# Rounding the forget gate's weights behind the fourth K0/V0 step instead of ahead of the first

### Which function is being tuned?

```python
def reference(x, c, w_ada, b_ada, g_mix, w_in, b_f, ...):     # x: 1 x 512 x 2048, float32
    c_act = jax.nn.silu(c)
    mod = c_act @ w_ada + b_ada                               # 2048 x 12288
    shift1, scale1, gate1, shift2, scale2, gate2 = jnp.split(mod, 6, axis=-1)
    h = modulate(rms_norm(x, g_mix), shift1, scale1)
    proj = h @ w_in                                           # q, k, v, f_logit (8 columns), u_g, v_g
    attn = forgetting_attention(rms_norm(q), rms_norm(k), v, f_logit + b_f)
    sgu = chunked_spatial_gating(gelu(u_g), gelu(v_g), g_sgu, w_s, b_s)
    x = x + gate1 * (concatenate([attn, sgu]) @ w_out)
    h2 = modulate(rms_norm(x, g_ffn), shift2, scale2)
    return x + gate2 * (jnp.square(relu(h2 @ w_ff1)) @ w_ff2)
```

### What does the change do?

ScalarE's wait for the four small loads and its rounding of `wf` are moved from ahead of the loop over the units to behind the fourth unit of the KV stage. On VectorE, the scaling of `gq` and the difference of `wf` move from behind the ada unit ("scale1", 4) to behind ("scale1", 14). What is computed stays the same.

```diff
@@ -646,9 +646,6 @@
                 x_stats(b)
             for b in range(NB):
                 x_copies(b)
-            act.wait_ge(small_loaded, 64)
-            act.activation(wf[:, :, 0:H], wf_raw[:, :, :], ACT.Copy).then_inc(wf_rounded, 1)
-
             for s, unit in enumerate(PLAN):
                 if unit[0] != "w":
                     continue
@@ -656,6 +653,9 @@
                 if name == "KV":
                     h_highs(u)
                 round_unit(s, name, u)
+                if (name, u) == ("KV", 3):
+                    act.wait_ge(small_loaded, 64)
+                    act.activation(wf[:, :, 0:H], wf_raw[:, :, :], ACT.Copy).then_inc(wf_rounded, 1)
                 if (name, u) == ("Q0", 1):
                     values_out(0)
                     keys_out(0, (0, 1))
@@ -983,7 +983,7 @@
                     ada_unit(s, m, t)
                     if m == "scale1" and t % 2 == 1:
                         mod_group(t // 2)
-                    if (m, t) == ("scale1", KU):
+                    if (m, t) == ("scale1", KC - 2):
                         dve.tensor_scalar(gq_scaled[:, :], vecs[:, V_GQ:V_GQ + 1], float(P) ** -0.5, None,
                                           ALU.mult).then_inc(gq_ready, 1)
                         dve.wait_ge(wf_rounded, 1)
```

### Where does the old version spend its time?

One profiled execution on the slowest core, in us unless ns is written; L12 is line 12 of the kernel. 1 busy time (PEld: TensorE's weight loads), 2 busy tenths in 40 slices (PEclk: granted clock), 3 DMA queues, 4 the chain that ended last, 5 costly groups with the idle time before them and its releaser, 6 DMA issues.

```text
span 787.5 us, 7585 instructions; the slowest of 8 cores (777.3 to 787.5 us)
## 1 busy us (share of the span) xinstructions
PE 673.5 (86%) x2824; PEld 525.5 (67%) x2824; DVE 635.7 (81%) x646; ACT 439.8 (56%) x601; POOL 47.0 (6%) x38
## 2 busy tenths in 40 slices
PE   5319998789869999978789983899999999999997
PEld 2318776566557678755667763788887777777775
DVE  2739987767778998866799799899987888887876
ACT  5523323336633263245586766588877767667664
POOL 1000000000000000001000006011111011000000
PEclk9758887777879999999899995899999999999999
DMA  8999999999979999999999999999999999999994
GB/s 251 333 319 308 335 334 342 335 339 332 347 262 293 338 338 348 336 317 347 345 346 321 339 345 345 335 333 342 344 346 318 349 344 348 333 340 340 345 343 177
DMA packets 37225, 258.60 MB, mean 328 GB/s; under 512 B 4155, under 2 KB 4411, under 8 KB 6853
## 3 DMA queue, kind: packets, MB, share of 16 engines
q1 hardware_dynamic: 36900, 256.55, 96.2%
q10 hardware_dynamic: 290, 1.58, 0.6%
HBM read 257.59 MB, written 0.52 MB: 328 GB/s over the span
## 4 chain that ended last, share of the span: by engine, by line
PE 34%; DMA 32%; DVE 22%; ACT 8%; issue 2%; SPq 0%; POOL 0%; POOLq 0%; ACTq 0%
DMA raw<-in_stream 30%; PE bank L1084 10%; PE bank L1086 10%; PE bank L1085 10%; DVE raw L785 10%; DVE w_lo L777 9%; ACT w_hi L446 3%; DMA span<-in_span 3%; PE bank L1166 2%; ACT sq L629 1%; PE bank L1306 1%; PE bank L1271 1%; ACT xhat L454 1%; ACT sq L475 1%; PE bank L1228 0%
## 5 line engine op out<-in xcount | busy, mean ns | idle before, releaser
L777 DVE TENSOR_TENSOR w_lo<-raw,w_hi 128x1024 fp32r<-128x1024 f32 x304 | 363.7, 1237 | 89.6 <-ACT w_hi L446 86.6
L446 ACT ACTIVATE w_hi<-raw 128x1024 fp32r<-128x1024 f32 x304 | 309.2, 1054 | 149.2 <-DMA raw<-in_stream 105.5
L1084 PE MATMUL bank<-w_hi,h_hi 128*128 128x512 f32 x608 | 257.9, 424 | 86.4 <-DVE w_lo L777 81.5
L1085 PE MATMUL bank<-w_hi,h_lo 128*128 128x512 f32 x608 | 249.6, 411 | 0.0
L1086 PE MATMUL bank<-w_lo,h_hi 128*128 128x512 f32 x608 | 249.2, 410 | 0.0
L785 DVE SCALAR_TENSOR_TENSOR raw<-raw,c_row 128x2048 f32<-128x2048 f32 x88 | 203.7, 2335 | 14.1 <-DMA raw<-in_stream 14.0
L1084 PEld LDWEIGHTS bank<-w_hi,h_hi 128*128 128x128 f32 x608 | 122.7, 202 | 127.3 <-DVE w_lo L777 74.0
L1086 PEld LDWEIGHTS bank<-w_lo,h_hi 128*128 128x128 f32 x608 | 122.4, 201 | 27.0
L1085 PEld LDWEIGHTS bank<-w_hi,h_lo 128*128 128x128 f32 x608 | 123.0, 202 | 23.5
L1084 PE MATMUL bank<-w_hi,ff_hi 128*128 128x512 f32 x128 | 51.9, 405 | 5.0 <-DVE w_lo L777 4.8
L1085 PE MATMUL bank<-w_hi,ff_lo 128*128 128x512 f32 x128 | 50.0, 390 | 0.0
(11 more groups left out here) (150 smaller groups left out, 478.6 us busy)
## 6 DMA issues: line engine op xcount, KB each, us to landing
raw<-in_stream SPq DMA_DIRECT2D x232, 1024.0 KB, 17.0
raw<-in_stream SPq DMA_DIRECT2D x16, 512.0 KB, 16.3
x_tok<-in_x SPq DMA_DIRECT2D x4, 1024.0 KB, 12.1
x<-in_x_own ACTq DMA_DIRECT2D x1, 1024.0 KB, 15.5
ws<-in_w_s_t ACTq DMA_DIRECT2D x1, 512.0 KB, 9.8
out<-y SPq DMA_DIRECT2D x2, 256.0 KB, 10.1
vecs<-in_vecs SPq DMA_DIRECT2D x1, 65.0 KB, 19.9
wf_raw<-in_w_f SPq DMA_DIRECT2D x1, 64.0 KB
```

The costliest lines, as they stand in the source:

```text
L446: act.activation(w_hi[:, half % HALVES, :, :], raw[:, SLOT[s], 2 * hf:2 * hf + 2, :], ACT.Copy).then_inc(w_rounded, 1)
L777: dve.tensor_tensor(w_lo[:, SLOT[s], 2 * hf:2 * hf + 2, :], raw[:, SLOT[s], 2 * hf:2 * hf + 2, :], w_hi[:, half % HALVES, :, :].bitcast(F3 ...
L1084: pe.matmul(dst, lhsT=hi, rhs=wh, start=start, stop=False)
L1085: pe.matmul(dst, lhsT=lo, rhs=wh, start=False, stop=False)
```

### What were the times without the change?

| | us |
|---|---|
| time, median of 3 runs (787.62 to 794.86) | 792.67 |
| the profiled execution's own time | 789.26 |
| its span, slowest core (cores 777.3 to 787.5) | 787.5 |
| PE busy / DVE busy / ACT busy | 673.5 / 635.7 / 439.8 |

### What happened to the run time?

Slower: a run takes 0.63% more time than it did.

The changed kernel took 791.66 us (median of 13 runs, 788.61 to 829.93), the kernel before 788.26 us in the same session (13 runs, 784.27 to 801.47). The ratio is 1.0063, 95% interval 1.0034 to 1.0093: slower by 0.6%, some 5 us, where 0.3% faster was forecast. Disturbed runs, such as that of 829.93 us, are left out of the ratio.

What follows compares the result with a forecast made beforehand. The prediction took the transfers streaming 258.6 MB of weights per core to set the pace. It summed 792.7 - 2 = 790.7 us and predicted 790.5 us, range 784.5 to 795.0 us.

Steps and rivals of the forecast that it cites:

- What removed the wait: Start: ScalarE's 20.2 us idle until 49.8 us leaves the chain, so the first step begins some 12 us earlier.
- The copy: Copy of 0.31 us, now behind the fourth step: no reader before the logits, so it costs nothing.
- VectorE's later difference: Subtraction on VectorE, now behind a later sum: no reader before the logits, so it costs nothing.
- The early lead of the transfers: Transfers from 50 to 65 us: 1.1 us gained by their share, 1.7 us by the bytes.
- comes out at the end: End: an engine 12 us ahead waits longer at 89.3 us; only the transfers' own 1 to 2.5 us are gained.
- a share of 1.00 behind 240 us: From 240 us on: the transfers' engines are busy all the time, so the weight stream sets the kernel's pace.
- a rival of the forecast: TensorE, earlier at work, keeps clock 0.81 for 20 us more: 4.3 us slower, 795.0 us; no chance of its own given.
- the sum: Whole kernel: 792.7 us before minus 2 us of kept transfer lead gives 790.7 us.

### Why the time did not fall

**What removed the wait worked, and was worth nothing.** The forecast was that ScalarE's wait of 20.2 us goes out of the chain and the first step starts some 12 us earlier. It does: VectorE took up the difference of the first step's weights at 51.2 to 53.6 us before and at 38.6 to 40.6 us after, over the eight cores. The copy took 0.29 us, and VectorE's later difference cost nothing that was seen: with only the operations on VectorE moved the kernel was at 1.0006 of the one before (0.9987 to 1.0025).

**The early lead of the transfers was right too.** Of the 12 us, 1 to 2.5 us of transfers were forecast to be kept. In the first 100 us the eight cores moved 313.8 GB/s on average before and 318.3 GB/s after, which is 0.45 MB or 1.3 us at 340 GB/s.

**The step that failed is the next one: that this lead "comes out at the end".** It was argued from a share of 1.00 behind 240 us. In three further sessions, in each of which the kernel before ran beside the changed one, the change moved the mean of the eight cores by +0.1, +0.8 and 0.0 us, each with a standard error of about 0.5 us: on average +0.3 us, with a standard error of 0.3 us, where -1.3 us had to be seen if the lead were kept. With the small loads issued earlier instead, and the old order kept, TensorE also began early, at 42.4 us, and the ratio to the kernel before was 1.0023 (1.0001 to 1.0044): no gain by that way either. **This is the main cause of the missing gain: the 0.45 MB that the transfers gain at the start are not in the time at the end (+0.3 us instead of -1.3 us); the wait that was removed is not on the path that sets the end.**

Where they are lost is shown only in part. The forecast passed over a stretch ahead of 240 us in which the transfers stand still at times: from 200 to 240 us those of the kernel before have a mean share of 0.93 over the eight cores, so a core that is late has something to catch up with there. With TensorE's first step held until some 60 us in the changed kernel, one session shows it: the eight cores had moved 1.0 MB less at 100 us, some 0.45 MB less at 240 us and no less at 400 us, and over 12 runs the mean of all cores was 790.7 us, as with the change alone and as in the kernel before. An earlier session speaks against a general rule: the same kernel was 1.2 MB behind at 100 us, 0.9 MB at 240 us and still 0.8 MB at 700 us, and over nine runs the mean core was 1.9 us later (785.9 against 784.0 us). Nor did the lead of the change shrink in that stretch: in the first session it was 0.45 MB at 100 us and still 0.4 MB at 240 us, then some 0.15 MB at 400 us, and at 500 us the changed kernel was 0.3 MB behind. Behind 240 us each of these differences is uncertain by 0.3 MB at the least, and mostly by 0.5 MB or more, since the cores of one run differ. So the stretch in which the lead is lost stays open, and so does why a lag was made up in one session and not in the other.

The Trainium skill, "HBM Reference", section "Specifications (TRN2)", says that the two cores of a pair share about 716 GB/s, some 358 GB/s for each when both stream. The traces agree with a bound near there, somewhat lower: 336 to 340 GB/s from 240 to 400 us on the eight cores of the kernel before, whose share there is 1.00.

**The loss of 0.6% fits a rival of the forecast, which the sum put at nothing; it is not isolated.** The rival: TensorE, at work earlier, has the lower clock for longer, 4.3 us for 20 us of it, 795.0 us. In that form it did not hold: in the profiled runs of the first session the mean clock of the eight cores is 0.90 before and 0.92 after. What these traces show is a differently placed low clock, in spells of some 160 us at 0.81. In the profiled run before, all eight cores were at 0.81 from 65 to 226 us; more than half of that is the stage of the eight K0/V0 steps, in which TensorE waits for the stream in any case. After, two cores had 0.81 from 151 to 312 us and from 367 to 527 us, and they were the last, 791.8 and 790.9 us, while four cores without it ended at 776.0 to 782.1 us. A core that was 4.8 us ahead at 200 us moved 3.1 MB less from 260 to 600 us, at a clock of 0.81, 0.89, 0.75 and 0.93 instead of 1.00, 0.93, 0.88 and 1.00, and ended 3.4 us later. Over the 12 runs of the changed kernel that the ratio of that session rests on, the spans fall in classes by the clock: 779.7 us above 0.925 (26 spans), 785.1 us from 0.895 to 0.925 (60), 790.0 us below (10); the slowest core was in one of the two lower classes in all 12 runs. The six cores with only the early spell, in the profiled run before, ended at 781.7 us on average. By these means a spell in the early stage costs some 2 us (an estimate across two kernels, from one profile of six cores that differ by up to 10 us), and one elsewhere more than 5 us.

The Trainium skill, "TensorE: Matmul & The Clock Gate", section "Seeing it yourself", tells of a peak-current limiter that takes a whole die to 13/16 of the clock, 81.2%. The level agrees with the 0.81 here.
**What stays open.** That the place of the spells made the 0.6% is the reading that fits that session; it is not isolated, since no profiled core of a later session had its spell at 65 us as all had in the first. So neither the change with TensorE's first step held nor the one with repeated multiplications in its gaps could be seen to move the spells. That the change moved them is read from one profile of each kernel; chance is not excluded. In the three later sessions the loss did not come again in full: the ratio of the changed kernel was 1.0036 (1.0008 to 1.0065), 1.0014 (0.9989 to 1.0038) and 0.9995 (0.9974 to 1.0016). In the first of these the slowest of the eight cores was 2.1 us later at an unchanged mean (784.0 us), with 6 of 72 spans of a core at a clock of 0.925 or less; why is not known, and with the gaps of TensorE filled by repeated multiplications it was gone (0.9990, 0.9954 to 1.0025), as far as nine runs can tell.

Of the forecast as a whole: the direction was wrong. The lead did not reach the end, and the clock, which the sum left out, is the likely reason for the loss, though it is not isolated. The time, 791.66 us, lies in the range of 784.5 to 795.0 us and only 1.2 us from the 790.5 us that were forecast, but that is luck: the sum started from 792.7 us, the median of three runs of the kernel before, and 13 runs of it gave 788.26 us.

### What carries over to other kernels?

Removing a wait at the start of a kernel that streams its weights gives the transfers a small lead (here 0.45 MB for 12 us of an engine's time), and a share of 1.00 late in the kernel does not show that the lead is kept. Look for every later stretch whose share is under 1.00, and measure at several points how many bytes have been moved; here the lead was not in the mean core at the end, while a lag of 1.0 to 1.2 MB was made up in one session and cost 1.9 us in another. Where the slowest of eight cores is the metric, read the mean core as well: it tells a change of the work (here none, 0.3 us) from a change of the scatter. And when TensorE's dense work is moved in time, compare where its clock is lower: in the slowest core here that was another stage, though it is not shown that the change did it.

### What did the runs show of the hardware?

- The granted clock's 0.81 comes in spells of about the same length, 159 to 162 us, in stages of different work (65 to 226, 151 to 312, 367 to 527, 499 to 658 us), with pieces of 3.4 us and more at 0.50 between, and the cores 2i and 2i+1 enter and leave them within 2 us of each other.
- The lower clock is met more often in one session than in another: the changed kernel had a mean clock above 0.925 in 26 of 96 spans of a core in the first and in 66 of 72 in the second.
- A clock of 0.81 slows the stream where TensorE is busy all the time: from 600 to 700 us the cores 6 and 7 of the kernel before, in a spell until 658 us, moved 326 and 328 GB/s, the six others 339 to 341 GB/s. In its spell core 6 moved 329 GB/s at a share of 0.99:

```profile
400.00:499.00 99.00, 76.73 (x327) 61.13 (x326) 88.99 (x87) 63.79 (x85) 13.09 (x4) 0.88 1.00 340
499.00:658.00 159.00, 159.00 (x630) 132.39 (x629) 129.30 (x110) 114.53 (x121) 19.13 (x12) 0.81 0.99 329
```

The stretch ahead of it had 340 GB/s at a share of 1.00, with TensorE busy 77% of the time; in the spell it is busy all the time.
